# First weight splits moved from GpSimd to ScalarE, and one gate product moved ahead of the first recurrent up-projection

## The diff under test

ScalarE makes the high parts of the first two weight blocks, between and behind its last modulation rows. GpSimd only subtracts; for the second block it first waits until all eight low parts of the first normalised activations are there. Gate product `ga` 6 moves from behind `upr` 0 to ahead of it, `ga` 7 from behind `upr` 1 to behind `upr` 0. The gate of product 6 goes to `gy[:, 0]`; gate 7 keeps its buffer, which is free once the second merged block is made, and ScalarE waits for that.

```diff
-    out += [("ga", m) for m in range(2, 6)]
+    out += [("ga", m) for m in range(2, 7)]
     for m in range(KC):
         out.append(("upr", m))
-        if m + 6 < KC:
-            out.append(("ga", m + 6))
+        if m + 7 < KC:
+            out.append(("ga", m + 7))
...
-    sga = [sq[:, m % 2, :] if m < 2 or m >= 6 else sgaA[:, m - 2, :] for m in range(KC)]
+    sga = [sq[:, m % 2, :] if m < 2 or m == 7 else gy[:, 0, :] if m == 6 else sgaA[:, m - 2, :] for m in range(KC)]
...
     def _(pool):
-        def high_of(name, m):
-            g, n = G[name, m], POS[name, m]
-            pool.wait_ge(raw_ld[n % RAW], n // RAW * 16 + 16)
-            pool.tensor_copy(wHi[:, g % 2, :], raw[:, n % RAW, :]).then_inc(s["hi_first"], 1)
...
                 pool.wait_ge(s["hi_first"], g + 1)
+                if g == 1:
+                    pool.wait_ge(s["lo_ready"], S_H1 + KC)
...
         for name, m in products():
-            if G[name, m] < 2:
-                high_of(name, m)
             low_of(name, m)
...
+        def first_high(name, m):
+
+            n = POS[name, m]
+            act.wait_ge(raw_ld[n % RAW], n // RAW * 16 + 16)
+            actf(wHi[:, G[name, m], :], raw[:, n % RAW, :], ACT.Copy).then_inc(s["hi_first"], 1)
+
         def first_normed():
...
-            for m in range(6, 16):
+            for m in range(6, 14):
                 mod_row(m)
+            first_high("xp", 0)
+            mod_row(14)
+            mod_row(15)
+            first_high("yr", 0)
...
         def ga_out(m):
...
-            if m >= 6:
-                act.wait_ge(s["merged_ready"], m - 5)
+            if m == KC - 1:
+                act.wait_ge(s["merged_ready"], 2)
             actf(halves(sga[m]), P[g % 2][:, :, 0:HALF], ACT.Sigmoid).then_inc(psum_free[g % 2], 1)
```

More of the change, by code:

```diff
@@ L693, in modulations @@
                 unturned.append(n)
-        for m in range(2, 6):
+        for m in range(2, 7):
             product("ga", m, hHi, hLo)
@@ L702, in _ @@
             modulations("upr", m)
-            if m + 6 < KC:
-                product("ga", m + 6, hHi, hLo)
-                modulations("ga", m + 6)
+            if m + 7 < KC:
+                product("ga", m + 7, hHi, hLo)
+                modulations("ga", m + 7)
         for m in range(KC):
@@ L1129, in _ @@
             mod_rows("upr", m)
-            if m + 6 < KC:
-                ga_out(m + 6)
-                mod_rows("ga", m + 6)
+            if m + 7 < KC:
+                ga_out(m + 7)
+                mod_rows("ga", m + 7)
             if 2 <= m < KC - 1:
```

## The computation

```python
h = rmsnorm(x, norm1_g) * (1 + sc1) + sh1          # sc1, sh1 from the modulation products
proj = h @ w_in                                    # split into xr, yr, xp, ga, gb
xr = dwconv_centred(xr, conv_w, conv_b)
hf, sf = rglru_dir(xr, ...)                        # forward and backward scans
hb, sb = rglru_dir(xr, ..., True)
branch_a = ((hf + hb) * jax.nn.gelu(yr)) @ w_up_rnn
branch_b = pool_mix(xp, pool_w, pool_b, pool_scale) @ w_up_pool
merged = jax.nn.sigmoid(ga) * branch_a + jax.nn.sigmoid(gb) * branch_b
x = x + g1 * (merged @ w_o)
h = rmsnorm(x, norm2_g) * (1 + sc2) + sh2
x = x + g2 * peer(h, peer_wq, peer_keys, peer_u, peer_v)   # expert retrieval, most of the time
```

## The kernel as it stood

| | |
|---|---|
| median of 3 runs | 2069.54 us (2068.25 to 2070.2) |
| profiled execution | 2063.68 us, span 2061.9 us |
| granted TensorE clock, mean | 0.988 |
| busy: PE / DVE / ACT / POOL | 97% / 76% / 42% / 45% |
| chain that ended last | PE 90%, DVE 4%, DMA 2%, ACT 1% |
| longest waits of PE's products | 8.0 us for the first `hLo`, 3.5 us for the first `aLo` |

### One profiled run, no edit

The page is one execution under the profiler, slowest core; times in us unless marked ns, Lnnn a source line. Parts: engine busy times, 40 slices in busy tenths (PEclk is TensorE's granted clock), DMA queues, the critical chain, the costliest instruction groups (busy, mean ns, idle before and its releaser), DMA issues.

```text
span 2061.9 us, 34650 instructions
## 1 busy us (share of the span) xinstructions
PE 2002.5 (97%) x11772; PEld 1865.2 (90%) x11772; DVE 1564.5 (76%) x2881; ACT 863.3 (42%) x1504; POOL 923.8 (45%) x654
## 2 busy tenths in 40 slices
PE   4999999999899999999999999999999999999997
PEld 3999999899799999998999999999999999999986
DVE  7559998342479999996666666657888888888887
ACT  3345555222423323233577777753232323232322
POOL 1233322333123577777666666663333333333342
PEclk9999999999899999999999999999999999999998
DMA  9312212434511588988888888779999999999993
GB/s 374 113 52 69 67 59 93 172 135 162 186 62 62 171 304 301 308 299 297 277 339 326 329 336 326 276 261 361 349 346 348 352 346 397 348 343 349 346 353 136
DMA packets 172903, 522.13 MB, mean 253 GB/s; under 512 B 18193, under 2 KB 71825, under 8 KB 171281
## 3 DMA queue, kind: packets, MB, share of 16 engines
q1 hardware_dynamic: 98224, 266.76, 36.9%
q0 software_dynamic: 55296, 201.35, 27.2%
q10 hardware_dynamic: 19296, 52.96, 6.4%
HBM read 462.79 MB, written 58.20 MB: 253 GB/s over the span
## 4 chain that ended last, share of the span: by engine, by line
PE 90%; DVE 4%; DMA 2%; ACT 1%; issue 1%; POOL 0%; SPq 0%; DVEq 0%; ACTq 0%; POOLq 0%
PE P L767 30%; PE P L857 29%; PE P L580 22%; PE P L791 5%; PE P L668 1%; PE P L612 1%; PE P L731 1%; DVE gq L1489 1%; DMA rows<-in_v_tab,Eg 1%; DMA x<-in_xT 1%; DMA raw<-in_wblk 1%; PE P L621 0%; ACT hs L881 0%; DVE hdir L1503 0%; DVE rstd L1307 0%
## 5 line engine op out<-in xcount | busy, mean ns | idle before, releaser
L881 ACT ACTIVATE wHi<-raw 128x1024 fp32r<-128x1024 f32 x330 | 346.3, 1049 | 1052.8 <-PE P L857 426.1
L519 POOL DMA_INDIRECT rows<-in_v_tab,Eg x192 | 217.6, 1133 | 385.9 <-DVE accB L1793 224.8
L502 POOL TENSOR_TENSOR wLo<-raw,wHi 128x1024 fp32r<-128x1024 f32 x128 | 308.5, 2410 | 179.1 <-ACT wHi L881 176.5
L767 PE MATMUL P<-hHi,wHi 128*128 128x448 f32 x1024 | 380.8, 372 | 3.1 <-POOL wLo L502 3.1
L496 POOL TENSOR_TENSOR wLo<-raw,wHi 128x1024 fp32r<-128x1024 f32 (+1 forms) x76 | 186.6, 2455 | 426.5 <-ACT wHi L881 419.5
L767 PE MATMUL P<-hLo,wHi 128*128 128x448 f32 x1024 | 377.6, 369 | 0.0
L767 PE MATMUL P<-hHi,wLo 128*128 128x448 f32 x1024 | 377.2, 368 | 0.0
L580 PE MATMUL P<-hHi,wHi 128*128 128x320 f32 x960 | 227.9, 318 | 10.7 <-DVE hLo L1334 8.0
L1757 DVE TENSOR_TENSOR pairs<-P,keysel 128x1024 f32<-128x1024 f32 x112 | 131.9, 1219 | 125.5 <-PE P L791 125.5
L1748 DVE TENSOR_TENSOR wLo<-raw,wHi 128x1024 fp32r<-128x1024 f32 x128 | 156.7, 1225 | 83.8 <-ACT wHi L881 77.7
L580 PE MATMUL P<-hLo,wHi 128*128 128x320 f32 x960 | 219.7, 310 | 0.0
(11 more groups left out here) (249 smaller groups left out, 3759.0 us busy)
## 6 DMA issues: line engine op xcount, KB each, us to landing
raw<-in_ublk SPq DMA_DIRECT2D x128, 512.0 KB, 4.5
raw<-in_v_tab SPq DMA_DIRECT2D x128, 512.0 KB, 6.2
raw<-in_wblk SPq DMA_DIRECT2D x104, 512.0 KB, 4.0
gel_scratch<-gel ACTq DMA_DIRECT2D x128, 224.0 KB, 4.5
gsr<-gel_scratch SPq DMA_DIRECT2D x128, 224.0 KB, 6.2
gate_scratch<-stage ACTq DMA_DIRECT2D x5, 4096.0 KB, 15.5
gates4a<-gate_scratch SPq DMA_DIRECT2D x16, 640.0 KB, 7.3
gates4b<-gate_scratch SPq DMA_DIRECT2D x16, 640.0 KB, 7.1
```

The lines of the kernel that those rows point to most:

```text
L502: pool.tensor_tensor(wLo[:, n % 2, :], raw[:, n % 4, :], wHi[:, n % 2, :].bitcast(f32), ALU.subtract).then_inc(raw_used[n % 4], 1)
L519: pool.indirect_dma_start(out=row(n), out_offset=None, in_=tab, in_offset=bass.IndirectOffsetOnAxis(ap=Eg[:, buf, at:at + 1], axis=0)).the ...
L767: last = nc.tensor.matmul(P[0][:, h, 0:TD], w_[:, h, k * 128:(k + 1) * 128], x_[:, k, C0:T], start=(k == 0 and a == 0 and b == 0), stop=(k ...
L881: return nc.scalar.activation(out, in_, f, **kw)
```

## On the chip

New time over old: 1.0024, so close to no change.

The changed kernel took 2070.92 us (median of 22 runs, 2066.01 to 2080.49) against 2067.14 us for the kernel before (22 runs, 2062.11 to 2072.52; its first three, shown ahead, had 2069.54). The ratio is 1.0024, 95% interval 1.0014 to 1.0035: 5.0 us slower (0.0024 x 2067), 2.9 to 7.2. The ratio is estimated over all runs of both kernels, so it need not be the quotient of the medians, which lie 3.8 us apart. The time is inside the forecast range. The loss is larger than the forecast +1.0 us; whether it lies beyond the 0.2% that the forecast named is not settled, since the interval reaches from 0.14% to 0.35%. The profiled execution after the change took 2072.21 us, span 2070.4 us.

The account below looks back on a forecast made before the run. TensorE was taken as the path, stopped 8.0 us for the first low activations and 3.5 us for the first aLo. The start's -2.0 us and the order's +3.0 us gave +1.0 us: 2070.4 us, range 2067.0 to 2073.0.

Parts of the forecast that it names:

- the forecast range: Whole kernel: 2067.0 to 2073.0 us around the predicted 2070.4 us.
- the 0.2% that the forecast named: Whole kernel: the +1.0 us change stays inside 0.2%; chances faster 0.10, same 0.82, slower 0.08.
- The start: First low activations: VectorE scaling ends 3.3 us earlier, 1.3 us come back for the second low part; -2.0 us.
- The gap ahead of upr 0: After gate product 6: upr 0 starts 8.8 us later, against 7.9 us of product moved ahead; +0.9 us.
- The wait at gate 7: After upr 1: TensorE waits about 2.8 us for the second merged block's chain, less 0.6 us today; +2.1 us.
- the sum for the new order: Reordered products around upr 0 to upr 2: +0.9 and +2.1 us, together +3.0 us.
- The forecast change of +1.0 us: Whole kernel: -2.0 us at the start plus +3.0 us from the new order.
- the strongest slower way: Second low part also stretched to 4.45 us and gate 7's wait delaying the next splits: 2074.5 us.
- the 2067.5 us given for that case: Whole kernel time if GpSimd's low part of upr 0 were not stretched to 4.45 us.

## Looking back

### Why the prediction was right in its range and wrong in its sum

The main cause of the measured outcome (5.0 us slower, interval 2.9 to 7.2) is the new order of the products. Two waits of TensorE on ScalarE's order, one ahead of upr 0 and one ahead of upr 2, with TensorE at half its clock behind each, cost more than the filled gap gains. With the new order alone, without the new splits, the kernel was 6.2 us slower than before (ratio 1.0030, 1.0013 to 1.0047). With both waits taken out of the changed kernel, by moving the eight aHi copies behind gate 5 and giving gate 7 its own buffer, it was 0.33% faster than before (0.9967, 0.9952 to 0.9983).

- **The start, forecast -2.0 us: the size held in the trace.** The gain was put at 3.3 us for a VectorE scaling that no longer meets GpSimd, and 1.3 us were to come back for the later second low part. The trace shows 3.59 us and 1.37 us, and the scans end 1.96 us earlier, counted from the copy of the modulation. The scaled 128x512 block took 2.70 us beside GpSimd's subtraction and 0.54 us without it. The Trainium skill, "SBUF — State Buffer", section "Who interferes with whom", says that VectorE and GpSimd share a pair of ports, and that of a VectorE instruction in a mode that takes two ports and a GpSimd instruction the one that issues first holds the pair to its end while the other stands. The trace agrees with 2.70 us against 0.54 us; which mode the scaling ran in it does not show. In the runs the gain is not shown: with the new splits alone the ratio was 1.0002 (0.9986 to 1.0017). One execution with the old splits had its modulation 6 us late and no clash at all (0.54 us), so the gain is not there every time. How often was not measured.
- **The gap ahead of upr 0: right in mechanism.** The forecast was that upr 0 would start 8.8 us later, behind ScalarE's eight aHi copies and a stretched low part on GpSimd; it started 8.74 us later. With the copies moved behind gate 5, and nothing else, the wait went away, and the stretch from the last state copy of the scans to the modulation block behind the last wo product took 151.26 us instead of 156.92. What the term left out is the clock: upr 0 itself took 9.52 us instead of 8.66, so the loss by the end of gate 6 and upr 0 was 1.68 us and not 0.9.
- **The wait at gate 7: right in mechanism, mis-sized.** TensorE was to stand ahead of upr 2 until VectorE's two operations, ScalarE's gate and a row copy were done, 2.8 us, less 0.6 us of an old wait: +2.1 us (2.2 by these numbers). The wait measured 3.63 us, in which VectorE's sum took 1.56 us instead of 0.82, beside GpSimd's low part for upr 2 (399.05 to 401.40 us). The next modulation step ran at half the clock (1.47 us from its first matmul to upr 2, against 0.78), and so did the first six matmuls of upr 2, which took 8.03 us instead of 7.15. Between the end of gate 6 and upr 0 and the end of upr 2 the loss grew by 4.66 us.
- **The step that failed** is therefore the sum for the new order, +0.9 and +2.1 = +3.0 us, which measured +6.35 us. Of the missing 3.35 us the lower clock behind the two waits accounts for 2.43 us (0.86 + 0.69 + 0.88) and the stretched VectorE sum for 0.74 us. A wait of TensorE was priced at its length alone.
- **The forecast change of +1.0 us** fell with that: -2.0 + 6.35 = +4.4 us, which agrees with the measured interval. That the forecast time of 2070.4 us lies only 0.5 us from the measured 2070.92 is luck: it was counted from 2069.54 us, the median of three runs of the kernel before, and 22 runs gave 2067.14. The time of the strongest slower way, 2074.5 us, was not reached, and its reason was not the right one: the second low part took about 2.4 us and was not stretched, and behind upr 2 no more delay was added (6.34 and 6.35 us). Nor did the low part of upr 0 run unstretched (4.39 us); the 2067.5 us given for that case do not follow from the numbers, since 4.45 us cut to 2.4 would take 2.05 us off, to about 2068.5.

### What to carry to other kernels

When a product is moved into a gap, check that what the next product needs (its weight split, the row behind it) does not now stand behind the very work that the gap was waiting for: here the place of eight copies in ScalarE's order alone was worth 5.66 us in the trace. When a buffer is reused one step earlier, look at what waits behind its new owner on the same engine: here a modulation row stood behind gate 7, and TensorE waited 3.63 us for it. Price a wait of TensorE with the slow matmuls that follow it, taken from the rows behind a wait of like length.

### What the runs showed of the hardware

- TensorE's granted clock falls to its lower level (1.2 GHz) behind waits that are broken by small matmuls too. Behind 1.45 us and 2.70 us with one modulation step between them, pairs of 128x320 matmuls came every 0.53 us instead of 0.29 from 374.0 to 379.0 us. With gate 7 in its own buffer, rows of 0.73 us followed in upr 2 behind waits of 1.07 and 0.66 us; with the eight copies moved too, the waits were 0.43 and 0.67 us, and the granted clock stayed at 1.00.
- A GpSimd subtraction that started while VectorE worked through its aLo subtractions and the two operations behind them is listed with 4.45 us (before) and 4.44 us (copies behind gate 5), where such low parts otherwise take 2.4 us. In both it ended 2.25 us behind the last of these VectorE operations, so most of the added length is read as waiting. The other way round, VectorE's last product of the scans took 2.91 us instead of 0.82 where a low part had begun 0.30 us ahead of it.
- The modulation steps before the first norm came every 0.89 us in six profiled executions and every 1.53 us in one, with the same instructions; the granted clock of that stretch (30 to 40 us) is listed as 1.00 in that one and in the kernel before and after alike. Why was not settled.
